# HGRN and memory weights turned to bf16 in DRAM, casts in rows of 2,048 elements, and their loads and the decay rows' transfers issued by SyncE

## The diff under test

The HGRN weights and the two memory weights get copies in bf16 in DRAM: 8, 4 and 2 casts of 512 KB of output each, put into GpSimd's queue at the second window. All DRAM-to-DRAM casts are written as rows of 2,048 elements, the even rows ahead of the odd ones. The loads into SBUF of `whg`, `wkv` and `wq` take these copies, without a cast, and are issued by SyncE, which also takes over the two transfers of the decay rows. SyncE now follows the table of times in the DeltaNet stage (a new stream W of one step holds the load of `whg`), with x tiles, decay rows and stores interleaved. `wq` is one transfer instead of eight.

```diff
     "E": (-80.0, -69.2),
+    "W": (-20.0,),
...
+    w_hg_h = nc.dram_tensor("w_hg_h", [128, 8, 2048], BF16, kind="Internal").ap()
+    w_kv_h = nc.dram_tensor("w_kv_h", [128, 8, 1024], BF16, kind="Internal").ap()
+    w_mq_h = nc.dram_tensor("w_mq_h", [128, 8, 512], BF16, kind="Internal").ap()
...
-    def sp_norm(e, N):
-        for ti in range(N.ntiles):
-            rows = rows_of(ti)
-            if ti >= 3:
-                e.wait_ge(n_dve, N.tag, "xs", ti - 3)
-            e.dma(N.xb[ti % 3][0:rows, :], N.rows(ti)).then_inc(*n_ld[ti % 3].up(N.tag, ti))
+    def norm_load(e, N, ti):
+        rows = rows_of(ti)
+        e.dma(N.xb[ti % 3][0:rows, :], N.rows(ti)).then_inc(*n_ld[ti % 3].up(N.tag, ti))
...
+    def rows4k(t, n):
+        return AP(t.tensor, t.offset, [[2048, 2], [4096, n // 2], [1, 2048]])
...
     (GpSimd, step G of window j)
+            if j == 1:
+                for i in range(8):
+                    e.dma(rows4k(w_hg_h[16 * i:16 * i + 16], 128), rows4k(w_hg[16 * i:16 * i + 16], 128)).then_inc(*c_hg.up(i))
+                for i in range(4):
+                    e.dma(rows4k(w_kv_h[32 * i:32 * i + 32], 128), rows4k(w_mem_kv[32 * i:32 * i + 32], 128)).then_inc(*c_kv.up(i))
+                for i in range(2):
+                    e.dma(rows4k(w_mq_h[64 * i:64 * i + 64], 128), rows4k(w_mq[64 * i:64 * i + 64], 128)).then_inc(*c_mq.up(i))
             for k in range(max(4 * j - 8, 0), min(4 * j - 4, 22)):
-                e.dma(w_ffn_in_h[k], w_ffn_in[k]).then_inc(*c_in.up(k))
-                e.dma(w_ffn_out_h[k], w_ffn_out[128 * k:128 * k + 128, :]).then_inc(*c_out.up(k))
+                e.dma(rows4k(w_ffn_in_h[k], 128), rows4k(w_ffn_in[k], 128)).then_inc(*c_in.up(k))
+                e.dma(rows4k(w_ffn_out_h[k], 64), rows4k(w_ffn_out[128 * k:128 * k + 128, :], 64)).then_inc(*c_out.up(k))
...
-        gdn_all(e, "pool", {"L": st_l, "R": st_r, "G": st_g, "A": st_a, "P": st_p, "E": st_e})
+        gdn_all(e, "pool", {"R": st_r, "G": st_g, "A": st_a, "P": st_p})
...
     def sp_gdn(e):
+        def st_n(ti):
+            if ti == 0:
+                for t0 in range(3):
+                    norm_load(e, NX, t0)
+            yield
+            yield
+            if ti + 3 < NX.ntiles:
+                e.wait_ge(n_dve, NX.tag, "xs", ti)
+                norm_load(e, NX, ti + 3)
...
+        def st_e(j):
+            (tok0, W, TT, cs, is_s) = GW[j]
+            e.wait_ge(g_dve, "GT", j)
+            e.dma(decay_h[j, :, 0:W], GT[:, 0:W]).then_inc(*g_dro.up(j))
+            yield
+            e.wait_ge(g_dro, j)
+            if j > 0:
+                e.wait_ge(g_pool, "qh", j - 1)
+                e.wait_ge(g_dve, "eGl", j - 1)
+            e.dma(eGbc[:, :, 0:W], AP(decay_h.tensor, decay_h[j].offset, [[0, 128], [256, 4], [1, W]])).then_inc(*g_dri.up(j))
+            yield
...
+        def st_w(j):
             if GW[j][4]:
+                e.wait_ge(c_hg, 7)
                 e.wait_ge(g_pe, "qs", 8, 1, 1)
                 e.wait_ge(g_dve, "kn", 8)
                 for k in range(8):
-                    e.dma(whg[:, k, :], w_hg[:, k, :]).then_inc(*wb_ld[k].up("hgrn"))
+                    e.dma(whg[:, k, :], w_hg_h[:, k, :]).then_inc(*wh_ld[k].up("hgrn"))
...
+        gdn_all(e, "sp", {"A": st_a, "N": st_n, "E": st_e, "W": st_w})
         e.wait_ge(g_dve, "S", 7, 1)
         e.dma(o_gdn_p, gS32[:, :, :]).then_inc(*g_so.up("S"))
...
     (GpSimd, after the DeltaNet)
         gdn_done(e)
-        for k in range(8):
-            e.dma(wkv[:, k, :], w_mem_kv[:, k, :]).then_inc(*m_kv.up(k))
         for v in range(2):
             load_b(v)
-        for k in range(8):
-            e.dma(wq[:, k, :], w_mq[:, k, :]).then_inc(*m_wq.up(k))
...
     (SyncE, after the DeltaNet)
             e.dma(mxb[ti][:, :], mem_prompt[128 * ti:128 * ti + 128, :]).then_inc(*m_ld[ti].up(ti))
+        e.wait_ge(c_kv, 3)
+        e.wait_ge(c_mq, 1)
+        for k in range(8):
+            e.dma(wkv[:, k, :], w_kv_h[:, k, :]).then_inc(*m_kv.up(k))
+        e.dma(wq[:, :, :], w_mq_h).then_inc(*m_wq.up(7))
         load(0)
         load(1)
```

More of the change, by code:

```diff
@@ L517, in build_program @@
     wa_ld = [sig("weights_a_k%d" % k, 16) for k in range(8)]
+    wh_ld = [sig("hgrn_weights_k%d" % k, 16) for k in range(8)]
     wb_ld = [sig("weights_b_k%d" % k, 16) for k in range(8)]
@@ L677, in build_program @@
     c_out = sig("ffn_out_cast", 16)
+    c_hg = sig("hgrn_weights_cast", 16)
+    c_kv = sig("mem_kv_weights_cast", 16)
+    c_mq = sig("mem_q_weights_cast", 16)
     g_dro = sig("gdn_decay_rows_out", 16)
@@ L698, in two @@
         return ps[:, :].rearrange("p (c t) -> p c t", c=2)[:, :, 0:W]
+    def rows4k(t, n):
+        return AP(t.tensor, t.offset, [[2048, 2], [4096, n // 2], [1, 2048]])
     def gdn_order():
         steps = []
-        for stream in "LRGAPBE":
+        for stream in "LRGAPBEW":
             for j in range(len(GW)):
@@ L1428, in pool_gdn @@
         pool_masks(e)
[L1429 to L1439, removed]
         def st_g(j):
@@ L1540, in st_p, with sp_gdn, st_a @@
             yield
-        def st_l(j):
+        gdn_all(e, "pool", {"R": st_r, "G": st_g, "A": st_a, "P": st_p})
+    def sp_gdn(e):
+        def st_n(ti):
[9 more added lines that the diff above has]
+            yield
+            yield
+        def st_e(j):
+            (tok0, W, TT, cs, is_s) = GW[j]
+            e.wait_ge(g_dve, "GT", j)
+            e.dma(decay_h[j, :, 0:W], GT[:, 0:W]).then_inc(*g_dro.up(j))
+            yield
+            e.wait_ge(g_dro, j)
[3 more added lines that the diff above has]
+            e.dma(eGbc[:, :, 0:W], AP(decay_h.tensor, decay_h[j].offset, [[0, 128], [256, 4], [1, W]])).then_inc(*g_dri.up(j))
+            yield
+        def st_a(j):
+            for step in range(6):
+                yield
+            if j == 7:
+                e.wait_ge(g_act, "cvo", 7, 5)
+                e.dma(o_conv_p, cvp[:, :, :]).then_inc(*g_cvo[0].up(7))
+            elif j == 8:
+                e.wait_ge(g_act, "cvo", 8, 5)
+                e.dma(o_conv_s, cvs[:, :, :]).then_inc(*g_cvo[1].up(8))
+            for step in range(7):
+                yield
+        def st_w(j):
             if GW[j][4]:
+                e.wait_ge(c_hg, 7)
                 e.wait_ge(g_pe, "qs", 8, 1, 1)
@@ L1740, in ha @@
                 for k in range(8):
-                    e.wait_ge(wb_ld[k], "hgrn")
+                    e.wait_ge(wh_ld[k], "hgrn")
                     m = e.mm(ps[0:TT, :], xnT[:, k, tok0 + TT * s:tok0 + TT * s + TT], whg[:, k, 1024:1536], start=(k == 0), stop=(k == 7))
@@ L2923, in sp_program @@
     def sp_program(e):
-        sp_norm(e, NX)
         sp_gdn(e)
```

## What the kernel has to compute

```python
xn = rmsnorm(x, g_pre_mix)
(hg_q, hg_f, hg_i, hg_gate, gdn_qkv, gdn_z, gdn_a, gdn_b,
 mem_q, gates) = _split_in(xn @ w_in)
# HGRN2: 4 heads, 128x128 state
f = lb + (1.0 - lb) * jax.nn.sigmoid(hg_f)
o_hg, s_hg_new = hgrn2_chunked(hg_q, 1.0 - f, hg_i, jnp.log(f), s_hg)
o_hg = rmsnorm(o_hg, g_hg_out) * jax.nn.silu(hg_gate)
# gated DeltaNet: causal convolution of width 4, 4 heads
qkv, conv_new = causal_conv(gdn_qkv, conv_buf, w_conv)
gq, gk, gv = jnp.split(jax.nn.silu(qkv), 3, axis=-1)   # then l2norm of gq, gk
beta = jax.nn.sigmoid(gdn_b)
glog = -jnp.exp(a_log) * jax.nn.softplus(gdn_a + dt_bias)
o_gdn, s_gdn_new = gdn_chunked(gq, gk, gv, beta, glog, s_gdn)
o_gdn = rmsnorm(o_gdn, g_gdn_out) * jax.nn.silu(gdn_z)
# memory attention, mem_k and mem_v of the prompt from rmsnorm(mem) @ w_mem_kv
s = jnp.einsum('bthd,bmhd->bhtm', mq, mem_k) * (MEM_HD ** -0.5)
o_mem = jnp.einsum('bhtm,bmhd->bthd', jax.nn.softmax(s, axis=-1), mem_v)
merged = g_hg * (o_hg @ w_br_hg) + g_gdn * (o_gdn @ w_br_gdn) + g_mem * (o_mem @ w_br_mem)
h = x + rmsnorm(merged @ w_out, g_post_mix)
gate, up = jnp.split(rmsnorm(h, g_pre_ffn) @ w_ffn_in, 2, axis=-1)
y = h + rmsnorm((jax.nn.silu(gate) * up) @ w_ffn_out, g_post_ffn)
```

## The kernel as it stood

| | before |
|---|---|
| time, median of 3 | 1638.97 us (1634.86 to 1846.45) |
| the profiled execution's own time; its span | 1636.47 us; 1634.6 us |
| spans of the 8 cores | 1614.0 to 1634.6 us |
| busy, share of the span | TensorE 87%, VectorE 48%, ScalarE 43%, GpSimd 34% |
| GpSimd's queue (software dynamic), 0 to 480 us | 34.98 MB, 49.0% of 16 engines |
| SyncE's queue (hardware dynamic), 0 to 480 us | 11.42 MB, 7.3% of 16 engines |
| TensorE's waits, 0 to 470 us | for the normalised memory rows (`mxs`) 9.8 us, for `wkv` 7.5 us, for `whg` 2.6 us |
| issue of one load of `whg` or `wkv` on GpSimd | 0.58 us |
| landing of the sample's convolution rows' store (`new_conv_s`, issued at 403.3 us) | 2.3 us |
| issue of `whg`, of `wkv`, of the state's store | from 414.1, 443.3, at 434.7 us |

### Profiler output for the unedited kernel

One profiled execution on the slowest core, in us unless ns is written; L12 is line 12 of the kernel. 1 busy time (PEld: TensorE's weight loads), 2 busy tenths in 40 slices (PEclk: granted clock), 3 DMA queues, 4 the chain that ended last, 5 costly groups with the idle time before them and its releaser, 6 DMA issues.

```text
span 1634.6 us, 29672 instructions; the slowest of 8 cores (1614.0 to 1634.6 us)
## 1 busy us (share of the span) xinstructions
PE 1426.9 (87%) x12327; PEld 879.4 (54%) x12438; DVE 786.4 (48%) x1248; ACT 695.3 (43%) x1344; POOL 548.1 (34%) x582
## 2 busy tenths in 40 slices
PE   3678888887569888888699999999999999999996
PEld 2467767666447667666444444445444444444542
DVE  4676666556427778565622222248532332323421
ACT  2786666566535556666522222256212112112221
POOL 4434555544424233212133333357322112112102
PEclk9789999898779878998699999999999999999998
DMA  8426656541776343423651111033751432423311
GB/s 178 111 85 80 102 87 88 76 67 28 134 145 166 93 117 117 78 40 66 109 111 32 27 27 27 14 114 112 245 194 72 149 114 100 150 98 109 137 52 46
DMA packets 44886, 159.21 MB, mean 97 GB/s; under 512 B 6444, under 2 KB 7696, under 8 KB 43664
## 3 DMA queue, kind: packets, MB, share of 16 engines
q0 software_dynamic: 31296, 110.49, 32.2%
q1 hardware_dynamic: 13456, 46.82, 8.3%
HBM read 191.34 MB, written 36.36 MB: 139 GB/s over the span
## 4 chain that ended last, share of the span: by engine, by line
PE 71%; DVE 10%; ACT 9%; DMA 4%; issue 3%; POOL 2%; POOLq 0%; DVEq 0%; ACTq 0%; SPq 0%
PE psum L106 69%; PE psum L111 2%; ACT L116 2%; ACT glnv L116 1%; DMA wkv<-w_mem_kv 1%; DMA wfi<-w_ffn_in_h 1%; DVE hS L121 1%; ACT mP L116 1%; DVE hth L158 1%; ACT hln L116 1%; ACT gth L116 1%; DVE xs L127 1%; DVE gGT L158 1%; DMA new_gdn_p<-gS 0%; DMA decay_h<-gGT 0%
## 5 line engine op out<-in xcount | busy, mean ns | idle before, releaser
L106 PE MATMUL psum<-hnT,wfi 128*128 128x512 bf16 (+1 forms) x1727 | 313.6, 341 | 5.0 <-DMA wfi<-w_ffn_in_h 3.4
L106 PEld LDWEIGHTS psum<-hnT,wfi 128*128 128x128 bf16 x1760 | 147.8, 98 | 169.2 <-DMA wfi<-w_ffn_in_h 4.2
L106 PE MATMUL psum<-xnT,wgate 128*128 128x512 bf16 (+1 forms) x937 | 190.2, 345 | 1.2
L116 ACT ACTIVATE fth<-psum 128x512 f32<-128x512 f32 x110 | 57.5, 523 | 235.3 <-PE psum L106 229.2
L116 ACT ACTIVATE mgth<-psum 128x512 f32<-128x512 f32 (+1 forms) x120 | 62.0, 522 | 197.7 <-DVE mgterm L133 116.5
L133 DVE SCALAR_TENSOR_TENSOR fs<-fth,psum 128x512 f32<-128x512 f32 x110 | 65.4, 594 | 143.4 <-ACT fth L116 142.6
L106 PEld LDWEIGHTS psum<-xnT,wgate 128*128 128x128 bf16 x960 | 83.2, 99 | 93.3 <-issue 3.6
L106 PE MATMUL psum<-wfoa,actT 128*128 128x512 bf16 (+1 forms) x566 | 129.7, 379 | 0.6
L101 POOL DMA_DIRECT2D wfi<-w_ffn_in_h x88 | 47.1, 536 | 234.4 <-PE psum L106 230.4
L106 PE MATMUL psum<-xnT,whg 128*128 128x256 bf16 (+1 forms) x864 | 101.3, 277 | 0.0
L133 DVE SCALAR_TENSOR_TENSOR mgterm<-mgth,psum 128x512 f32<-128x512 f32 (+1 forms) x80 | 47.5, 594 | 110.8 <-PE psum L106 94.4
(11 more groups left out here) (333 smaller groups left out, 2762.6 us busy)
## 6 DMA issues: line engine op xcount, KB each, us to landing
wfi<-w_ffn_in_h POOLq DMA_DIRECT2D x88, 512.0 KB, 3.6
w_ffn_in_h<-w_ffn_in POOLq DMA_DIRECT2D x22, 512.0 KB, 15.2
xt<-x_prompt SPq DMA_DIRECT2D x16, 512.0 KB, 4.5
oxt<-x_prompt SPq DMA_DIRECT2D x16, 512.0 KB, 3.9
y_prompt<-fyt SPq DMA_DIRECT2D x16, 512.0 KB, 2.6
wgate<-w_in_gates POOLq DMA_DIRECT2D x8, 768.0 KB, 7.1
w_ffn_out_h<-w_ffn_out POOLq DMA_DIRECT2D x22, 256.0 KB, 16.2
wfoa<-w_ffn_out_h POOLq DMA_DIRECT2D x17, 256.0 KB, 3.8
```

Of the source, the lines that this page charges most:

```text
L106: return self.go(self.h.matmul(out, lhsT=lhsT, rhs=rhs, start=start, stop=stop))
L116: return self.go(self.h.activation(out=out, in_=in_, func=func, **kw))
```

## A guess before measuring

It took DeltaNet rounds as bound by TensorE and its waits, the hand-over by DMA. Gains of 5.7 + 2.7 + 7.5 = 15.9 us, less 2 us for added casts, took 1639 to 1625 us, range 1612 to 1638.

## On the chip

The edit cost 2.4% of the run time.

The change made the kernel slower: 1679.36 us, median of 4 runs, against 1637.26 us, median of 4, for the kernel before; the ratio is 1.0245, 95% interval 1.0192 to 1.0298, so that it is slower is clear, and that it is so by more than 2% is not. The profiled execution took 1678.48 us, its slowest core a span of 1676.6 us.

The account below looks back on a forecast made before the run.

Parts of the forecast that it names:

- rows of 2,048 elements put nothing on the path: All DRAM-to-DRAM casts: writing them as 2,048-element rows was forecast to cost nothing on the path.
- The step on the fourteen added casts: Second window: 7 MB hold DMA about 59 us, mostly fitting where DMA stands at 0.25; 2 us charged.
- The strongest way to the other side: Casts saturate DMA from 100 to 220 us; three rounds late by 6 to 8 us each, gain eaten: about 1645 us.
- The hand-over from the DeltaNet to HGRN and memory: From 422 to 467 us, bound by DMA at 0.98; removing f32 reads and casts there gives 15.9 us.
- The store of the state: DeltaNet state's store at the hand-over: 2.3 us instead of 8.05, as HGRN weights are in by then; 5.7 us back.
- The memory rows: At the hand-over: landing falls from 7.2 us to near the 4.5 us of an x tile; 2.7 us back.
- TensorE's wait for the memory weights: At the hand-over: the 7.5 us wait should go, as half the bytes move without a cast.
- The move of the decay rows to SyncE: DeltaNet stage: GpSimd freed of decay transfers was forecast to put nothing on the path.

## Looking back

### Why the prediction was wrong

It said 1625 us, a small gain, and 1679.36 us were measured.

The step that failed most was the sentence that rows of 2,048 elements put nothing on the path. They are the main cause, and in them the outermost dimension of 2: with the change otherwise as it is and the rows named with an outermost dimension of 16 instead, the kernel took 1645.01 us. So 34 of the 42 us by the medians (the ratio to before falls from 1.0245 to 1.0057) came from that number 2. Packets under 512 B went from 48,964 back to 6,852, the issue of a cast on GpSimd from 0.80 to 0.55 us, and a stand of GpSimd of 23.6 us in front of a cast, with the DMA engines at 0.39 meanwhile, was gone. The Trainium skill, "DMA: Bandwidth & Descriptors", section "Why a DMA increments its semaphore by 16 and not by 1", says that a transfer is laid over the largest number of DMA engines, at most 16, that divides the outermost dimension that isn't 1 of both its access patterns. By that rule each cast ran on two engines. This pair of runs agrees, and so does the stand: with four such casts outstanding the DMA share was 0.53, which is 8.5 of 16 engines, and 0.27, which is 4.3, once the two smaller ones were through. The order in which the rows are named changes with the 2 as well; no run parts the two, but order alone gives no reason for those shares.

The diff had the 2 in plain sight. It was read as the order of the rows, and nothing in the profile of before could show its cost, since no cast there was written so. With the casts of the kernel before written in this way and nothing else changed, the kernel took 1661.46 us, 26.8 more: decay rows waited about 10 us in GpSimd's queue behind casts that weren't through. With the decay rows moved to SyncE as well, 22 us were lost (1657.12 us), nearly all by GpSimd's stand. The stand came in all three kernels that had outermost 2 and the decay rows on SyncE, and in none of the others; with the decay rows of the change back on GpSimd it was gone. In the change it ended when the casts issued before it were nearly through: the DMA share had fallen to 0.10. That GpSimd's own wait for each decay row is what otherwise lets its queue drain, and why the stand comes at just that cast, is argued and not shown.

The step on the fourteen added casts was right in kind and too small. It let them hold DMA for about 59 us and charged 2 us. DMA stood at 0.99 from 132 to 187 us; an x tile landed in 19.25 us (the median before was 4.5), and the decay rows of the third and the fourth window took 21.6 and 19.7 us. Measured by the start of each window's decay scan on VectorE, windows 3 to 5 lost 31.8 us. With the outermost dimension at 16, windows 3 to 5 still lost 8.5, 10.9 and 3.4 us, 22.8 in all, of which the other windows gave 7 back. The error was to compare the casts' total with the idle share of the engines. A mean share of 0.25 has room for bytes; it doesn't say when a transfer behind a queue of casts lands. How the casts are written sets this price too: the same burst as whole blocks took 1671.54 us, 26.5 more than in rows with 16 outermost. The same bytes put in two casts for each window, as whole blocks, took 19 us off the span of a profiled execution against one burst of whole blocks, though three executions of that kernel differed by 25 us, and one burst of whole blocks moved to where no x tile is left cost no less (1678.08 us), for a decay row stood behind it.

The strongest way to the other side named this very course, three windows late by 6 to 8 us each; they were late by 8 to 13 us. It was priced at 1645 us, well inside the 2%, and a result slower by over 2% had a chance of 0.04. That the kernel with 16 outermost took just 1645 us is in part luck: its three windows lost the 18 to 24 us that were named, but others gave 7 back, and the gain set against them was 6.7 us and not 15.9.

The hand-over from the DeltaNet to HGRN and memory was forecast to give 15.9 us and gave 5.1. Its terms:
- The store of the state, 5.7 us. It did land in 2.0 us instead of 8.0. But before, GpSimd's last products of the DeltaNet ended at 440.3 us and the store at 442.8 us, so there were 2.5 us to win. After, SyncE's first issue at 493.0 us follows GpSimd's products (491.5 us) and a VectorE step, not the store.
- The memory rows, 2.7 us: 7.2 became 6.0 us.
- TensorE's wait for the memory weights, 7.5 us: 4.8 us of it stayed. Eight issues took 6.8 us on SyncE against 4.3 us on GpSimd, and the last lands 12.5 us after its issue.

The move of the decay rows to SyncE was rightly taken as free: with whole casts and none added it took 1632.47 us, ratio 0.9991.

### What to carry to other kernels

Read the outermost dimension of every DMA's access pattern before its row length. A 2 there cost this kernel DMA engines, packets, issue time and in the end GpSimd itself, and none of it shows in a profile taken before. When bulk transfers are added, ask which small transfer of the chain will be issued while they are outstanding: its landing time sets the price, not the mean share of the DMA engines. Count a faster wait only down to the next thing that ends about then.

### What the runs showed of the hardware

- How bulk transfers are cut into packets bears on how long another queue waits. Behind fourteen whole casts an x tile took 38.96 us, behind the same fourteen in 2,048-element rows with 16 outermost 17.88 us; the two kernels differ in nothing but how the casts are written (1671.54 and 1645.01 us), and their packets of 8 KB and more are 1,573 and 645. The Trainium skill, "DMA: Bandwidth & Descriptors", section "Queues, rings and completion order", says that each DMA engine changes between queues at whole packets; the two runs agree.
- Casts with an outermost dimension of 2 can leave half of the DMA engines and more idle while GpSimd can't go on: with four of them outstanding and nothing else, the DMA share was 0.53 and then 0.27.
- GpSimd can stand 13 to 31 us at the issue of a DMA with no semaphore to wait for, as it did in three kernels here. The profile shows it as "issue".
- A transfer of 4 KB on GpSimd's queue landed in 1.6 us in the kernel before, in 9.5 us (median) behind casts with 2 outermost, and in 42.34 us behind fourteen of them.
